# Block sums of the source behind the first two straight pairs, large transfers in pieces, and sums of weight blocks on GpSimd

**Profiler page.** The page is one execution under the profiler, slowest core; times in us unless marked ns, Lnnn a source line. Parts: engine busy times, 40 slices in busy tenths (PEclk is TensorE's granted clock), DMA queues, the critical chain, the costliest instruction groups (busy, mean ns, idle before and its releaser), DMA issues. The chain is left out here.

```text
span 3487.7 us, 55877 instructions
## 1 busy us (share of the span) xinstructions
PE 3320.8 (95%) x23506; PEld 2819.6 (81%) x23506; DVE 2188.5 (63%) x3286; ACT 1475.5 (42%) x2153; POOL 333.9 (10%) x277
## 2 busy tenths in 40 slices
PE   6999999989999999999989999988999997989998
PEld 5889879779897989878768898876888875669896
DVE  5556565666566656555576466556858664778585
ACT  4334356644244424355744243434424332644242
POOL 0000325400000000042600000010000001400000
PEclk9999999999999999999999999999999999999999
DMA  2232320022322232220022322312222241022322
GB/s 105 93 106 94 111 79 10 26 88 95 105 94 94 94 107 93 89 102 33 15 73 97 103 97 85 132 50 85 93 95 99 88 155 46 14 85 94 106 93 83
DMA packets 54682, 296.89 MB, mean 85 GB/s; under 512 B 6048, under 2 KB 6944, under 8 KB 36384
## 3 DMA queue, kind: packets, MB, share of 16 engines
q1 hardware_dynamic: 54432, 293.31, 24.9%
HBM read 291.19 MB, written 2.10 MB: 84 GB/s over the span
## 5 line engine op out<-in xcount | busy, mean ns | idle before, releaser
L556 ACT ACTIVATE tile_hi<-raw_tiles 128x1024 fp32r<-128x1024 f32 (+3 forms) x354 | 488.9, 1381 | 521.2 <-PE bank L473 424.0
L622 DVE TENSOR_TENSOR tile_lo<-raw_tiles,tile_hi 128x1024 fp32r<-128x1024 f32 (+3 forms) x354 | 582.2, 1645 | 147.1 <-ACT tile_hi L556 138.2
L471 PE MATMUL bank<-hid_hi,tile_hi 128*128 128x512 f32 x1312 | 519.0, 396 | 41.1 <-DVE tile_lo L622 40.9
L472 PE MATMUL bank<-hid_lo,tile_hi 128*128 128x512 f32 x1312 | 516.4, 394 | 0.0
L473 PE MATMUL bank<-hid_hi,tile_lo 128*128 128x512 f32 x1312 | 515.9, 393 | 0.0
L488 PE MATMUL bank<-src_hi,tile_hi 128*128 128x512 f32 x1072 | 422.7, 394 | 9.1 <-DVE tile_lo L622 7.6
L489 PE MATMUL bank<-src_lo,tile_hi 128*128 128x512 f32 x1072 | 419.1, 391 | 0.0
L490 PE MATMUL bank<-src_hi,tile_lo 128*128 128x512 f32 x1072 | 418.3, 390 | 0.0
L471 PEld LDWEIGHTS bank<-hid_hi,tile_hi 128*128 128x128 f32 x1312 | 249.7, 190 | 102.4 <-issue 46.8
L473 PEld LDWEIGHTS bank<-hid_hi,tile_lo 128*128 128x128 f32 x1312 | 249.9, 190 | 52.9
L472 PEld LDWEIGHTS bank<-hid_lo,tile_hi 128*128 128x128 f32 x1312 | 250.2, 191 | 51.6
(11 more groups left out here) (401 smaller groups left out, 6626.9 us busy)
## 6 DMA issues: line engine op xcount, KB each, us to landing
raw_tiles<-in_gu SPq DMA_DIRECT2D x132, 1024.0 KB, 4.9
raw_tiles<-in_down SPq DMA_DIRECT2D x96, 704.0 KB, 4.1
raw_tiles<-in_w_in SPq DMA_DIRECT2D x46, 512.0 KB, 3.6
raw_tiles<-in_a_in SPq DMA_DIRECT2D x17, 512.0 KB, 3.6
raw_tiles<-in_w_out SPq DMA_DIRECT2D x16, 512.0 KB, 3.6
raw_tiles<-in_w_mem SPq DMA_DIRECT2D x16, 512.0 KB, 3.6
masks<-in_masks SPq DMA_DIRECT2D x4, 1948.0 KB, 8.1
raw_tiles<-in_b_in SPq DMA_DIRECT2D x9, 512.0 KB, 3.7
```

The costliest lines, as they stand in the source:

```text
L471: nc.tensor.matmul(bank, wh, hi[:, c, 0:p.n], start=(c == 0), stop=False)
L472: nc.tensor.matmul(bank, wh, lo[:, c, 0:p.n], start=False, stop=False)
L556: nc.scalar.activation(self.tile_hi[:, u % 2, 0:width(u)], self.tile_raw[:, u % R, 0:width(u)], ACT.Copy).then_inc(hi_ready, 1)
L622: v.tensor_tensor(self.tile_lo[:, u % R, 0:width(u)], self.tile_raw[:, u % R, 0:width(u)], self.tile_hi[:, u % 2, 0:width(u)].bitcast(F32) ...
```

**Starting point.**

| | before |
|---|---|
| median of 3 runs | 3487.24 us (3480.0 to 3488.65) |
| profiled execution: own time, span | 3489.51 us, 3487.7 us |
| PE busy | 3320.8 us (95%) |
| PE weight loads | 2819.6 us (81%) |
| DVE busy | 2188.5 us (63%) |
| ACT busy | 1475.5 us (42%) |
| POOL busy | 333.9 us (10%) |
| mean granted clock of PE | 0.98 |

**Task.**

```python
x = x + 0.5 * swiglu(rms_norm(x, norm_ffn1[l]), w_gate[l], w_up[l], w_down[l])   # layers 0, 1
...
x = x + mix @ w_out[l]
x = x + 0.5 * swiglu(rms_norm(x, norm_ffn2[l]), ...)                             # layers 0, 1
...
def conv_ffn(h, w_up, conv_w, conv_b, w_down):                                   # layers 2, 3
    a, b = split(h @ w_up, 2)
    a = sum(pad(a)[:, j:j + T] * conv_w[j] for j in range(3)) + conv_b
    return (silu(a) * b) @ w_down
```

**Change tried.** The turns are no longer made by the residual product (`turn_chunk` in `add_residual`, `turn_hi_half` in `square_added`), nor is its tile order `PAIRED` any more. The scaled source `fresh` is kept whole in the room of the weight sums, and all four turns are made from it in the first two units of the gated product that follows (`make_turns` on VectorE, `turns_hi` on ScalarE), each into a place of its own. So that these two units are straight pairs, the first half of every feed-forward part has its blocked pairs at 3, 5, 7, 9, where it was 1, 3, 5, 7, 9 in all but the first part of the kernel. The four sums of weight blocks of each blocked pair run on GpSimd. The transfers beside the weights (masks, weights of the compression) are cut in pieces and issued in the units from 3 to 8 of the projection rather than all in unit 5.

```diff
-FIRST_BLOCKED, EARLY_BLOCKED, LATE_BLOCKED = (3, 5, 7, 9), (1, 3, 5, 7, 9), (0, 2, 4, 6, 8, 10)
+EARLY_BLOCKED, LATE_BLOCKED = (3, 5, 7, 9), (0, 2, 4, 6, 8, 10)
...
-        self.open_turns = at("open_turns", [P, 4 * HALF], self.AT_HID + (KF // 2 - 2) * T)
-        self.open_fresh = at("open_fresh", [P, KD, T], self.AT_HID + (KF - KD) * T)
+        self.turn_raw = at("turn_raw", [P, KD // 2, 4 * HALF], self.AT_TURN + 4 * (KD // 2) * HALF)
+        self.fresh = at("fresh", [P, KD, T], self.AT_SUM_HI)
...
     def masks_load(self):
-        return self.masks[:, :], self.dram["masks"]
+        edges = [NCB * k // 4 for k in range(5)]
+        return [(self.masks[:, a:b], self.dram["masks"][:, a:b]) for a, b in zip(edges, edges[1:])]
...
-                    if i == 5 and p.beside:
-                        sp.wait_ge(rstd_ready, p.rstds)
-                        for to, src in p.beside:
+                    for k, (to, src) in enumerate(p.beside):
+                        if i == 3 + 6 * k // len(p.beside):
+                            if k == 0:
+                                sp.wait_ge(rstd_ready, p.rstds)
                             sp.dma_start(to, src).then_inc(beside_loaded, 16)
...
             @block.gpsimd
             def _(pool):
                 for u, (p, i) in enumerate(units):
+                    if p.in_blocks(i):
+                        self.add_weights(pool, own, landed[u % R], u, p, i)
...
             # in the blocked pair, TensorE
+                    if i == p.blocked[0]:
+                        pe.wait_ge(own["turn_ready"], p.turns + KD // 2)
...
             # ScalarE, in each unit
-                    if source == "x" and u < 2:
-                        for j in (2 * u, 2 * u + 1):
-                            self.turn_hi_half(act, own, self.open_turns[:, :], j, j)
+                    if p.kind == "gated" and p.normed and i < 2:
+                        self.turns_hi(act, own, p, i)
...
             # VectorE, in each unit
                     if is_pair(u - 1):
                         self.multiply_gate(dve, own, u - 1, *units[u - 1])
-                    if in_blocks(u + 1):
-                        self.add_weights(dve, own, landed[(u + 1) % R], u + 1, *units[u + 1])
                     if u < last:
                         split_lo(u + 1)
...
                     if p.kind == "gated":
+                        if p.normed and i < 2:
+                            self.make_turns(dve, own, p, i)
                         split_sums_lo(u + 1, 0)
                         split_sums_lo(u + 1, 1)
                         self.scale_straight(dve, own, u, p, i)
...
+    def add_weights(self, pool, own, landed, u, p, i):
+        g, s, R = self.nc.gpsimd, self.nth_blocked[p.pairs + i], self.SLOTS
...
+        pool.wait_ge(landed, 16 * (u // R + 1))
+        if p.normed and i == p.blocked[0]:
+            pool.wait_ge(own["turned"], p.turns + KD // 2)
         if s:
+            pool.wait_ge(own["multiplied"], self.before_blocked(s - 1) + 1)
+        g.tensor_tensor(total(0), raw(3), raw(2), ALU.add).then_inc(added_up, 1)
         if s:
+            pool.wait_ge(own["multiplied"], self.before_blocked(s - 1) + 5)
+        pool.wait_ge(added_up, 4 * s + 1)
+        g.tensor_tensor(total(2), total(0), raw(0), ALU.subtract).then_inc(added_up, 1)
+        pool.wait_ge(added_up, 4 * s + 2)
+        g.tensor_tensor(total(1), raw(1), total(2), ALU.subtract).then_inc(added_up, 1)
         if s:
+            pool.wait_ge(own["unit_done"], self.unit_blocked[s - 1] + 1)
+        g.tensor_tensor(total(3), raw(0), raw(3), ALU.subtract).then_inc(added_up, 1)
...
+    def turns_hi(self, act, own, p, i):
+        for j in (2 * i, 2 * i + 1):
+            act.wait_ge(own["turned"], p.turns + j + 1)
+            self.nc.scalar.activation(self.turn_hi[:, j, :], self.turn_raw[:, j, :], ACT.Copy).then_inc(own["turn_hi_ready"], 1)
+
+    def make_turns(self, dve, own, p, i):
         v, step = self.nc.vector, own["turn_step"]
         half = lambda at, k: at[:, k * HALF:(k + 1) * HALF]
+        dve.wait_ge(own["next_ready"], p.fresh + KD)
+        for j in (2 * i, 2 * i + 1):
+            early, late, raw, n = self.fresh[:, j, :], self.fresh[:, KD // 2 + j, :], self.turn_raw[:, j, :], p.turns + j
+            v.tensor_tensor(half(raw, 3), half(early, 1), half(early, 0), ALU.subtract).then_inc(step, 1)
+            v.tensor_tensor(half(raw, 1), half(late, 1), half(early, 1), ALU.subtract)
+            dve.wait_ge(step, 2 * n + 1)
+            v.tensor_tensor(half(raw, 0), half(late, 1), half(raw, 3), ALU.subtract).then_inc(step, 1)
+            dve.wait_ge(step, 2 * n + 2)
+            v.tensor_tensor(half(raw, 2), half(late, 0), half(raw, 0), ALU.subtract).then_inc(own["turned"], 1)
+        for j in (2 * i, 2 * i + 1):
+            dve.wait_ge(own["turn_hi_ready"], p.turns + j + 1)
+            v.tensor_tensor(self.turn_lo[:, j, :], self.turn_raw[:, j, :], self.turn_hi[:, j, :].bitcast(F32), ALU.subtract).then_inc(own["turn_ready"], 1)
...
     # add_residual
-            if p.paired_next() and i % 2:
-                self.turn_chunk(dve, own, self.temps[:, 4, :], fresh, self.turns_raw, i // 2, p.turns + i // 2, between)
-            else:
-                between()
+        between()
...
     # nsa_products
-                         arranges=True, beside=[(w1_k, self.dram["w_ck1"]), (w1_v, self.dram["w_cv1"]), (w2[:, 0], self.dram["w_ck2"]), (w2[:, 1], self.dram["w_cv2"]),
-                                 self.masks_load()])
+                         arranges=True, beside=[(w1_k[:, 0:8], self.dram["w_ck1"][:, 0:8]), (w1_k[:, 8:16], self.dram["w_ck1"][:, 8:16]),
+                                 (w1_v[:, 0:8], self.dram["w_cv1"][:, 0:8]), (w1_v[:, 8:16], self.dram["w_cv1"][:, 8:16]),
+                                 (w2[:, 0], self.dram["w_ck2"]), (w2[:, 1], self.dram["w_cv2"]),
+                                 *self.masks_load()])
```

More of the change, by code:

```diff
@@ L41 @@
 DECAYED_AT = (7, 12)
-PAIRED = [0, 4, 1, 5, 2, 6, 3, 7]
 HALF = T // 2
@@ L163, in paired_next @@
         return self.kind == "residual" and self.next_gain is not None and self.next.kind == "gated"
-    def tile(self, i):
-        return PAIRED[i] if self.kind == "residual" and self.next_gain is not None and self.paired_next() else i
     def in_blocks(self, i):
@@ L176, in makes_beside, with feed_forward @@
         return tuple(range(2 * (i - first), 2 * (i - first) + 2)) if first <= i < first + KD // 2 else ()
-FIRST_BLOCKED, EARLY_BLOCKED, LATE_BLOCKED = (3, 5, 7, 9), (1, 3, 5, 7, 9), (0, 2, 4, 6, 8, 10)
-def feed_forward(up, down, layer, factor, next_gain, taps=None, tap_bias=None, opens=False):
+EARLY_BLOCKED, LATE_BLOCKED = (3, 5, 7, 9), (0, 2, 4, 6, 8, 10)
+def feed_forward(up, down, layer, factor, next_gain, taps=None, tap_bias=None):
     half = KF // 2
@@ L186, in feed_forward @@
     for part in range(2):
-        blocked = LATE_BLOCKED if part else FIRST_BLOCKED if opens else EARLY_BLOCKED
+        blocked = LATE_BLOCKED if part else EARLY_BLOCKED
         out.append(Product("gated", (up, layer * KF + part * half, KD), half, "x", same_norm=part == 1, blocked=blocked, offset=part * half, taps=taps, tap_bias=tap_bias))
@@ L371, in chain @@
             p.turns = turns - KD // 2 if p.kind == "gated" else turns
+            p.fresh = fed - KD
             p.normed = p.kind != "residual" and not p.same_norm
-            p.after_turns = p.kind == "gated" and p.normed and k > 0
             rstds += p.normed
@@ L428, in _ @@
                         n = self.SLOT if p.kind == "gated" else kc * P
-                        sp.dma_start(self.tile_raw[:, u % R, 0:n], self.weight_part(name, at, p.stride * p.tile(i))).then_inc(landed[u % R], 16)
+                        sp.dma_start(self.tile_raw[:, u % R, 0:n], self.weight_part(name, at, p.stride * i)).then_inc(landed[u % R], 16)
                     if u == R - 1:
@@ L435, in _ @@
                         sp.dma_start(self.mem, self.dram["mem"]).then_inc(mem_loaded, 16)
-                    if i == 5 and p.beside:
-                        sp.wait_ge(rstd_ready, p.rstds)
-                        for to, src in p.beside:
+                    for k, (to, src) in enumerate(p.beside):
+                        if i == 3 + 6 * k // len(p.beside):
+                            if k == 0:
+                                sp.wait_ge(rstd_ready, p.rstds)
                             sp.dma_start(to, src).then_inc(beside_loaded, 16)
-                        total_beside += len(p.beside)
+                            total_beside += 1
                 if total_beside:
@@ L482, in straight_pair @@
                     for bank, blocks in ((gate_bank, (0, 1)), (up_bank, (3, 2))):
-                        for k, c in enumerate(PAIRED):
+                        for c in range(KD):
                             if i == 0 and blocks[0] == 0:
-                                pe.wait_ge(src_ready, p.src + k + 1)
```

(104 more changed lines are left out.)

11 lines of the change are left out of this document (removed).

**Forecast.** TensorE was taken to bound the kernel, busy 95% of the span, so only its waits and slow matmuls could be won. 62 + 9 + 8 + 8 - 5 - 12 = 70 us gave 3418 us, 8 times in 10 between 3398 and 3446.

**After the run.** Change in run time: -1.8%.

The kernel after takes 3422.53 us (median of 4 runs, 3421.09 to 3423.56), the kernel before 3486.09 us in the same comparison (3480.0 to 3488.65): a ratio of 0.982, with a 95% interval of 0.9803 to 0.9837, or 64 us less. The forecast was 3418 us.

What follows compares the result with a forecast made beforehand.

Steps and rivals of the forecast that it cites:

- The four residual products behind a mixer: Residual products ahead of a gated one: moving the turns out takes back all 15.6 us lost at each of four boundaries, 62 us.
- The fifth product: A fifth boundary with a residual product: its 6.0 us wait, about 9 us with its slow matmuls, would be won.
- The pieces: Last input projection: transfers in pieces should save its 7.3 us wait, 8 us with its slow clock.
- The gated products: Products after the residual ones, receiving the turns: 8 us of waits gone, against 5 us lost and 12 us charged.
- 12 and 5 us of costs: Gated products: 12 us for a first blocked pair's wait and VectorE's extra work; 5 us for five blocked pairs becoming straight.
- 8 us of waits gone: Blocked pair directly behind the residual product: it becomes straight, so the 8.1 us of waits for the carried copy go.
- free inside 20.9 us: Sums on GpSimd: four take 6 us, free within a straight and a blocked pair, except where the first waits for turns.
- The strongest way to a slower kernel: GpSimd and VectorE hold each other up, 65 blocked pairs each 1 us late, clock falls: some 130 us, 3550 us; slower 0.05.

**Why the prediction was right, and where its terms were off.**

The main cause is that the block sums of the source left the residual products ahead of a gated one. With that part alone the kernel took 3413.44 us against 3484.82, 71 us less, and the five residual products concerned shrank by 55 us, the same as in the whole change. What they had cost was an order, not work: the low part of the next weight tile stood in VectorE's order behind the turn's low part, which waited for a copy by ScalarE. With the turns left in place and only the next tile's split put ahead of that wait, the kernel took 3437.32 us: 47.5 us less, with VectorE as busy as before (39.3 us in the first of these products).

Point by point:

- The four residual products behind a mixer were to give 62 us, four times the 15.6 us counted in the first. They gave 14.2, 10.6, 12.6 and 11.1 us, 48.5 together. This is the term that was mis-sized. All four had the same 8.7 us of waits, but the rest was slow matmuls, and the granted clock was 0.88, 0.97, 0.91 and 0.94: the product that was read and multiplied by four was the most throttled one of that execution (the second product, with 0.97 there, had 0.86 in the kernel with the pieces alone). The 1.2 us pause ahead of the next product, new after, was left out too. The pauses are 5 us of the missing 14, the clock the other 9.
- The fifth product was to give 9 us and gave 6.7, of which 6.0 are its waits.
- The pieces were to save 8 us: with them alone the last input projection fell by 9.6 us and the kernel took 3474.0 us against 3487.46. In the whole change the memory product ahead of it grew by 1.6 us.
- The gated products were to be 9 us slower on balance (12 and 5 us of costs, 8 us of waits gone). They are 1.6 us slower, but not as told. The plain layers' first halves gain 13.9 us: 5.9 us at the kernel's opening, where a 4.8 us wait in the first blocked pair is gone, and 2.2 to 3.4 us each in the other three, although each has a blocked pair fewer: a wait of 1.2 to 2.4 us for the sum of squares, and one of 1.1 us for the carried copy in two of them, went with the turns. The convolution layers lose 15.7 us.
- The step that failed in kind is "free inside 20.9 us" for the sums on GpSimd. It looked at whether the sums would be ready in time, and they are (5.9 us for four, where 6 were said). But they slow VectorE, which in the convolution layers has the taps to compute, and TensorE waits there 12 times for VectorE's first addition out of a blocked pair's banks, 11.5 us in all. With the sums back on VectorE the kernel took 3405.9 us, some 17 us less than the whole change; with the sums alone moved it took 3498.34 us, 13.5 us more than before. With an idle load on GpSimd whose results no product used, the kernel was 50 us slower than without it, some 5 us of them for a wait that came with the load. The strongest way to a slower kernel, GpSimd and VectorE holding each other up, was thus the right mechanism at about an eighth of its stated size (17 us of 130): such a wait is 0.7 to 1.0 us long, near the 1 us assumed, but only 13 blocked pairs of 60 have it (65 was the number before the change), and in the first convolution layer's two products the granted clock was 0.97 and 1.00.
- The mixers differ by 6.2 us in sum (512.8 us before, 506.6 after), for which the prediction had nothing. In the profiles of the six other kernels they take 505.4 to 508.1 us, whether the turns moved or not. So the 512.8 us of this one execution of the kernel before stand alone, and the gain is more likely chance than an effect of the change; its cause stays open. That execution took 3489.51 us, 3 us above the median.

The total was close (3418 forecast, which is the profiled span of 3487.7 us less 70, and 3422.53 measured) because errors went against each other: of the forecast 70 us, 16 too many from the five residual products, against 7 too many charged to the gated ones and 6 of mixers not foreseen. With 1 us lost at the start that gives the 66.5 us between the profiled spans; the medians differ by 64.

The Trainium skill, SBUF — State Buffer, section "SBUF: two separate sides", says that VectorE and GpSimd share a pair of ports as an exclusive lock, held for a whole instruction: whichever starts first gets it, a GpSimd operation or a VectorE operation in a two-port mode or, against a GpSimd operation that reads SBUF, one with two SBUF inputs. The trace agrees: VectorE operations with two SBUF inputs ended 0.54 to 0.55 us behind GpSimd's, those that read PSUM kept their 0.41 to 0.43 us, and a 2.29 us operation that had started first kept its time.

**What to carry to other kernels.**

When the engine that bounds a kernel waits for a helper engine, write down that helper's order between the last release and the awaited result, and look for a wait in it on a third engine: putting the awaited operation ahead of that wait gave back two thirds of what taking the work out of the stage gave. Before work goes from VectorE to GpSimd, look not only at whether it is ready in time but at which VectorE operations run beside it with their tensors in SBUF, and whether TensorE waits for one of them. And when a loss is waits plus a slow clock, read the granted clock of each place where the pattern occurs before multiplying.

**What the hardware showed that was not expected.**

- A GpSimd operation of 128x512 made VectorE's operations with two SBUF inputs take 1.68 to 1.82 us, in place of 0.68 to 0.75 us, and one with a single SBUF tensor and a column of parameters up to 1.41 us, in place of 0.49. The recorded time of either engine holds the time in which it is blocked: GpSimd's first sum, which began inside a long VectorE operation, shows 2.64 us, the last two of the same set 1.29.
- Residual products with the same three waits of 2.9 us took between 10.6 and 14.2 us more than without them in one execution, by the granted clock of the stretch (0.97 to 0.88), and the same product had 0.97 in one kernel and 0.86 in another that doesn't touch it. With those waits gone the clock was 1.00 in all four of these products.
